# An order of PSUM banks of its own for the out-projection, and a later first sum of squares in the last block

**Profiler page.** The page is one execution under the profiler, slowest core; times in us unless marked ns, Lnnn a source line. Parts: engine busy times, 40 slices in busy tenths (PEclk is TensorE's granted clock), DMA queues, the critical chain, the costliest instruction groups (busy, mean ns, idle before and its releaser), DMA issues.

```text
span 1888.7 us, 30839 instructions; the slowest of 8 cores (1886.4 to 1888.7 us)
## 1 busy us (share of the span) xinstructions
PE 1853.7 (98%) x8989; PEld 873.5 (46%) x9164; DVE 1531.9 (81%) x2224; ACT 817.3 (43%) x1612; POOL 78.4 (4%) x152
## 2 busy tenths in 40 slices
PE   8999999999999999999999999999999999999997
PEld 4444444444444444444444444444444444444446
DVE  4398668976999868999768986799679997799975
ACT  6633256533444315444156533655244442444432
POOL 0000000000000000000000000000000000000000
PEclk9999999999999999999999999999999999999999
DMA  8744544353444434444544454343434444455562
GB/s 181 179 76 82 90 73 82 71 112 68 90 90 90 90 67 90 90 89 85 96 70 76 79 100 79 68 83 75 84 73 90 90 90 80 78 103 104 107 134 90
DMA packets 38782, 172.00 MB, mean 91 GB/s; under 512 B 2912, under 2 KB 19424, under 8 KB 20448
## 3 DMA queue, kind: packets, MB, share of 16 engines
q0 software_dynamic: 21312, 151.00, 44.1%
q1 hardware_dynamic: 17312, 19.03, 3.2%
HBM read 312.63 MB, written 8.39 MB: 170 GB/s over the span
## 4 chain that ended last, share of the span: by engine, by line
PE 90%; DVE 4%; issue 3%; ACT 2%; DMA 1%; DVEq 0%; ACTq 0%; SPq 0%
PE bank L681 41%; PE bank L568 15%; PE bank L750 12%; PE bank L500 7%; PE bank L639 3%; PE bank L633 3%; PE bank L743 3%; PE bank L416 2%; PE bank L782 2%; PE bank L559 2%; DVE x_sb L1466 1%; ACT sq L821 1%; DVE hT L1161 1%; DMA x_sb<-x 1%; DVE acc L1156 1%
## 5 line engine op out<-in xcount | busy, mean ns | idle before, releaser
L681 PE MATMUL bank<-side 128*128 128x512 bf16 x1508 | 370.5, 379 | 5.1 <-DVE x_sb L1466 3.2
L750 PE MATMUL bank<-y_sb,wslot 128*128 128x512 bf16 x1351 | 297.3, 379 | 1.3
L681 PE MATMUL bank<-hT,wslot 128*128 128x512 bf16 x1002 | 259.0, 379 | 1.2
L681 PEld LDWEIGHTS bank<-side 128*128 128x128 bf16 x1536 | 149.3, 98 | 186.4 <-issue 8.6
L750 PEld LDWEIGHTS bank<-y_sb,wslot 128*128 128x128 bf16 x1376 | 134.6, 98 | 162.4
L821 ACT ACTIVATE sq<-x_sb 128x512 f32<-128x512 f32 (+1 forms) x126 | 77.7, 616 | 298.4 <-DVE x_sb L1466 272.7
L1033 ACT ACTIVATE gx<-bank 128x512 f32<-128x512 f32 x128 | 76.5, 597 | 292.6 <-PE bank L681 292.6
L1156 DVE TENSOR_TENSOR acc<-acc,sq 128x512 fp32r<-128x512 f32 (+1 forms) x126 | 85.1, 676 | 93.4 <-ACT sq L821 93.4
L681 PEld LDWEIGHTS bank<-hT,wslot 128*128 128x128 bf16 x1024 | 99.9, 98 | 120.9 <-issue 1.0
L1521 POOL DMA_DIRECT2D wslot<-wt x133 | 70.2, 528 | 1620.9 <-PE bank L681 721.0
L568 PE MATMUL bank<-side 128*128 128x512 bf16 x561 | 135.4, 379 | 1.1 <-DVE bank L1270 0.2
(11 more groups left out here) (157 smaller groups left out, 2817.1 us busy)
## 6 DMA issues: line engine op xcount, KB each, us to landing
wslot<-wt POOLq DMA_DIRECT2D x133, 1024.0 KB, 8.9
x_sb<-x SPq DMA_DIRECT2D x8, 1024.0 KB, 16.3
gx<-wt POOLq DMA_DIRECT2D x6, 1024.0 KB, 9.9
out<-x_sb SPq DMA_DIRECT2D x9, 512.0 KB, 12.4
wslot<-wt POOLq DMA_DIRECT2D x8, 512.0 KB, 9.6
out<-x_sb SPq DMA_DIRECT2D x14, 256.0 KB, 2.6
wsb_sb<-wsb SPq DMA_DIRECT2D x2, 1024.0 KB, 8.7
side<-wt POOLq DMA_DIRECT2D x1, 1024.0 KB, 18.1
```

What stands on the lines that cost most here:

```text
L681: i = e.matmul(banks[b][:, :], lhsT=left[:, u, k, :], rhs=right[:, k, :], start=(fresh and k == 0), stop=(k == 3), skip_group_check=True)
L750: i = e.matmul(banks[b][:, :], lhsT=W[:, dd, c, :], rhs=y_sb[:, c, tb * TB:(tb + 1) * TB], start=(c == 0), stop=(c == KI - 1))
```

**Starting point.**

- median of 3 runs: 1891.04 us
- the profiled execution: 1890.32 us, span 1888.7 us (its slowest core)
- TensorE (PE) busy: 1853.7 us (98%)
- VectorE (DVE) busy: 1531.9 us (81%)
- ScalarE (ACT) busy: 817.3 us (43%)
- chain that ended last: PE 90%, DVE 4%, issue 3%, ACT 2%, DMA 1%
- granted TensorE clock: 0.998 to 0.999 on the eight cores

**Task.**

```python
def reference(x, ...):
    for i in range(4):
        h = rmsnorm(x, norm_g[i])
        x = x + (mixer_a if i % 2 == 0 else mixer_b)(h, ...)   # out-projection y @ w_out is the mixer's last step
    return rmsnorm(x, final_g)

def mixer_a(h, ...):            # chunked gMLP
    u, v, z = split(h @ w_in, 3)                # each 2048 wide
    mixed = tril(w_s) @ rmsnorm(v) + b_s        # per chunk of 128 tokens, 8 channel groups
    return (u * mixed * silu(z)) @ w_out        # 2048 -> 1024

def mixer_b(h, ...):            # short gated convolution
    b, c, xs, z = split(h @ w_in, 4)
    return (b * conv3(c * xs) * silu(z)) @ w_out
```

**Change tried.** Outside the last stage, the sixteen groups take their banks from a fixed list of eight, gone through twice, whatever mixer the stage had. The running bank counter, which the last stage still uses, is set to 0 after a gMLP stage too. In the last block the first sum of squares is issued after the third group instead of the second, directly ahead of the second sum. No computation is added or left out.

```diff
+OUT_BANKS = (4, 1, 3, 7, 0, 5, 2, 6)
...
                 for i in range(2 * KD if s == 0 else 0):
                     self.norm(s, T + (i // KD) * TB, i % KD)
-                self.bank = 4
+                self.bank = 0
...
                             k = 2 * dp + dd
-                            self.take((s, "o", k, tb))
+                            self.take((s, "o", k, tb), OUT_BANKS[(2 * k + tb) % 8])
                             self.norm(s, p * T + tb * TB, k)
...
                         i.then_inc(full[b], 1)
-                        if final and k:
+                        if final and k == 2:
+                            last_sums(0)
+                        if final and k > 1:
                             last_sums(k - 1)
```

**Estimate beforehand.** The prediction took TensorE to set the time almost everywhere. Its terms, 2.7 + 0.5 + 1.1 = 4.3 us off 1891.0 us, gave 1886.8 us, range 1884.5 to 1889.8 us.

**After the run.** The kernel needs nearly the same time, 0.25% less.

The changed kernel takes 1885.79 us (median of 11 runs) against 1890.87 us before, measured beside it. The ratio is 0.9975, with a 95% interval of 0.9967 to 0.9983, so the gain is small but clear of noise, and well within 2%. The profiled execution took 1885.58 us, and its slowest core spans 1884.0 us.

What follows compares the result with a forecast made beforehand.

Steps and rivals of the forecast that it cites:

- TensorE is busy for 98% of the span: Whole kernel: TensorE sets the time almost everywhere, busy 98%; no matmuls are removed, so only its waits can go.
- The handovers to a convolution stage: Where a gMLP layer hands over to a convolution layer: two 1.6 us waits shrink to 0.24 us each, 2.7 us won.
- The forecast of the new wait: A few products after a gMLP-to-convolution handover: a 0.24 us wait for ScalarE's copy, as seen between two convolution layers.
- The handovers between gMLP stages: Waits of the gMLP's v products where one gMLP stage follows another: 0.5 us of 0.9 us won.
- the step that ScalarE's copy would hold up TensorE here too: Handovers between two gMLP stages: the reason given for counting only 0.5 us of the 0.9 us as won.
- The last block: Sums of squares at the end: the first's 1.57 us wait goes, some 0.4 us returns at the second, 1.1 us won.
- The danger: Strongest way to slower: old stage still holds banks 4, 1, 3, 7; seven handovers wait about 1.6 us, net 1898 us.

**Why the prediction was right.**

The main cause: at each of the two handovers from a gMLP stage to a convolution stage, TensorE stood still for 1.6 us, because the out-projection's last group had filled PSUM bank 3, and the next stage's second product writes bank 3: it had to wait until VectorE had added that group to the residual. The new list puts the last group elsewhere. A kernel with nothing changed but the last two of the eight banks exchanged after gMLP stages, so that bank 3 came second to last, gained 3.7 us of the 4.8 (1887.41 us); the changed kernel with bank 3 put last again lost it all, at 1893.24 us, with 6.3 us of such waits at four handovers. The other 1.1 us is the last block, where the first sum of squares moved one group later: that change alone gained 1.0 us (1890.08 us), too little to tell from none by the total time, but its waits show it.

The forecast was 4.3 us less, 1886.8 us; measured were 4.8 us less, 1885.75 us. Point by point:

- *TensorE is busy for 98% of the span, so only its waits can go.* Right. The change removes no matmul, and the waits that went account for 4.7 of the 4.8 us.
- *The handovers to a convolution stage give back 2.7 us, two waits of 1.6 us less a new one of 0.24 us each.* Right. The waits for the addition fell from 3.2 us to none, and the waits for ScalarE's copy, which the fifth product of the stage needs, rose from 0.5 to 1.0 us (four of 0.25): 2.7 us net. The forecast of the new wait came from a handover between two convolution stages, which had the same work on VectorE and ScalarE but did not touch the disputed bank, and that is why it fitted.
- *The handovers between gMLP stages give back 0.5 of 0.9 us.* A little low, and for a wrong reason. There were only 0.7 us to win, since the row's 0.9 us counts a matmul that the trace did not record, and all 0.7 came back. What failed is the step that ScalarE's copy would hold up TensorE here too: no such wait appeared. In the timeline the last addition to the residual has one sum of the next stage's weights (1.22 us) ahead of it in VectorE's queue here, not four of about 0.6 us each, and the copy ends 2.4 us after the next stage's first product starts, against 3.6 us at a handover to a convolution stage.
- *The last block gives 1.1 us: the first sum's wait of 1.57 us goes, one of some 0.4 us returns at the second sum.* Right; the wait that returned is 0.31 us, so 1.3 us was won. With this part alone the sums' waits fell from 2.7 to 1.4 us, and the time from the second stage to the end by 1.2 us.
- *The danger, that the new first banks are still held when the output groups start* (1898 us): did not happen. No wait of the output groups appears in the profile after. That early first banks brought nothing either is shown by the kernel with the old first banks and two exchanged, which gained as much as the full list without the change to the last block (1887.41 us against 1887.44 us).

By the waits the sum is 2.7 + 0.7 + 1.3 = 4.7 us. The total time agrees with 4.8 us, and so do the profiled cores, counted from the first product of the second stage to the end: 4.9 us.

**What to carry to other kernels.**

When two stages share a ring of buffers, look at the seam: which buffer does the last producer of one stage fill, and how soon does the next stage write it? Give the buffers that are asked for first to the groups that finish earliest; here an exchange of two entries was worth as much as a new order of all eight. The Trainium skill, Perfetto Trace Analysis, section Matmuls, asks that independent groups rotate through the banks so that evacuation overlaps the next matmuls; the trace agrees inside the out-projection, which has no such wait, but a plain rotation still cost 1.6 us at the seam, so the order there counts too.

A gain at such a seam can end where the next wait on the same chain begins: before forecasting, look for a seam that does not touch the disputed buffer, and take its wait as what will be left. It has to be of the same kind: the wait of 0.24 us seen between two convolution stages came back where a convolution stage follows, and did not where a gMLP stage follows.

**What the runs showed of the hardware beyond expectation.**

The wait at the seam came less from the addition itself (0.68 us) than from what was queued ahead of it on VectorE: four weight sums from 455.09 to 457.69 us in the changed kernel, while the output group ended about 456.0. This is read from the timeline; no run moved these sums. The Trainium skill, PSUM — Partial Sum Buffer, section Engine vs sequencer instructions, calls VectorE's queue strictly first in, first out, and the trace agrees: the addition starts at 457.69, directly behind them.

Eight cores that all run the same program differ by 2.3 us when they leave the first stage (245.12 to 247.41 us in the kernel before), but over the remaining 1641 us by only 0.2 us. Differences of a microsecond, lost in the total time (the last block alone: ratio 0.9985 to 1.0003), could be read from that second number (there 1.2 us less, one execution of eight cores each).
